# Choice of experts behind both residuals, gated queries inside the row chain, prompt ranks closed on their own, first gather products on both sides of the samples' ranks

### What is the reference?

```python
proj = x @ w_in                      # queries, keys, values, gates of both groups
q_b  = silu(qb)                      # HGRN2 queries, "gated queries"
h_a, C, n, m = _mlstm_scan(q_a, k_a, v_a, i_log, f_log, C0, n0, m0)   # i_log, f_log: the row chain
h_b, S       = _hgrn2_scan(q_b, k_b, v_b, f_log_b, S0)
x = layernorm(ALPHA * x + concat(h_a, h_b) @ w_out)
logits = x @ w_router + b_router
top_v, top_i = top_k(logits, 4)      # choice of experts
gates = softmax(top_v)
# each assignment is put into a row of its expert's block: its rank among the expert's tokens
for expert e: y[rows of e] = swiglu(x[rows of e] @ w_gate[e], x[rows of e] @ w_up[e]) @ w_down[e]
x = layernorm(ALPHA * x + sum(gates * y) + sigmoid(x @ w_ple_gate) * (p @ w_ple_proj))
```

### What does the change do?

The gated queries (`QB` times its sigmoid) are multiplied inside the row chain, ahead of its second scan, and no longer after the chain. The choice of experts for tile 0 stands after the second tile's norm and the samples' statistics, not before the second tile's residual. Each half of a residual is followed by its statistics. ACT copies the keys (`KBt`) before the scale of the second norm, and PE forms the HGRN2 end state (`prompt_states_b`) ahead of the second tile's transposes; the samples' transposes go before the sum of the second tile's router parts. The ranks of the prompt tiles are closed and signalled on their own; DVE makes their one-hot columns before the samples' choice. PE then does the first gather products of the prompt tokens on either side of the samples' ranks, and adds the samples' products afterwards.

```diff
@@ PE
+                last.then_inc(S["rank_mm"], 1)          # end of prompt_ranks
+            def sample_ranks():
+                pe.wait_ge(S["pick_ok"], 3)
                 for j in range(2):
                     rank(2, j, order_b[:, 1, :], pick[:, j, :].unsqueeze(1).to_broadcast([P, 2, NE]), 2 * NE)
...
             pe.wait_ge(S["kbt_ok"], 2)
+            prompt_states_b()
             transpose_normed(1)
             row_stats(2)
             route_parts(1)
-            prompt_states_b()
+            transpose_normed(2)
             route_sum(1)
-            transpose_normed(2)
             prompt_states_a()
             route_parts(2)
             normalisers()
+            prompt_ranks()
             route_sum(2)
-            prompt_ranks()
             sample_rows()
-            sample_ranks()
...
+            def gather_prompt(k, at, bank, c0, w):
+                for i in range(2):
+                    for q in range(3):
+                        mm(ps[:, bank, at * w:(at + 1) * w], xb[:, i, q, k * P:(k + 1) * P], OH[:, i, c0:c0 + w],
+                           start=i == 0 and q == 0, stop=False)
+            def gather_samples(k, at, bank, c0, w):
+                return mm(ps[:, bank, at * w:(at + 1) * w], xb_s[:, k * P:(k + 1) * P], OH[0:3 * NS, 2, c0:c0 + w],
+                          start=False, stop=True)
...
             pe.wait_ge(S["OH_first"], 1)
-            for n in range(2):
-                gather(4 * n, 4, ROW_BANKS[n], 0, 128)
+            gather_prompt(0, 0, ROW_BANKS[0], 0, 128)
+            sample_ranks()
+            gather_prompt(4, 0, ROW_BANKS[1], 0, 128)
+            pe.wait_ge(S["OH_first"], 2)
+            gather_samples(0, 0, ROW_BANKS[0], 0, 128)
+            for k in range(1, 4):
+                gather_prompt(k, k, ROW_BANKS[0], 0, 128)
+                last = gather_samples(k, k, ROW_BANKS[0], 0, 128)
+            last.then_inc(S["rows_mm"], 1)
...
@@ ACT
-            norm_scale(1, 5)
             act.wait_ge(S["turned_mm"], 8)
             for i in range(2):
                 f(KBt[:, i, :], ps[:, KEY_BANKS[i], :], ACT.Copy).then_inc(S["kbt_ok"], 1)
+            norm_scale(1, 5)
...
+            part(1, 1)
             part(2, 0)
-            part(1, 1)
@@ DVE
                     step(nc.vector.memset(fl[:, src], -1.0e30))
+                dve.wait_ge(S["gates_by_act"], 6)
+                tt(QB[:, :, :], QB[:, :, :], T[2][:, :, :], ALU.mult).then_inc(S["mix_ok"], 1)
+                dve.wait_ge(S["mix_ok"], 1)
                 step(nc.vector.tensor_tensor_scan(m, fl, w, -1.0e30, ALU.add, ALU.max))
...
             gate_rows2()
-            dve.wait_ge(S["gates_by_act"], 6)
-            tt(QB[:, :, :], QB[:, :, :], T[2][:, :, :], ALU.mult).then_inc(S["mix_ok"], 1)
-            dve.wait_ge(S["mix_ok"], 1)
             mix(1)
...
                             stt(xs[:, i, c], xs[:, i, c], ALPHA, new, ALU.mult, ALU.add).then_inc(S["r1_ok"], 1)
+                        dve.wait_ge(S["r1_ok"], 2 * i + half + 1)
+                        step(nc.vector.bn_stats(lns[:, i, half, :], xs[:, i, c]))
...
-            top_experts(0)
-            chosen(0)
             mixer_residual(1)
-            norm(1, 5)
+            norm_stats(1, 5)
+            norm_apply(1, 5)
             mixer_residual(2)
             tile_stats(2)
             spread_stats()
+            top_experts(0)
+            chosen(0)
             norm_stats(2, 6)
             norm_apply(2, 6)
             rest_of_samples(0)
             top_experts(1)
             chosen(1)
             rest_of_samples(1)
+            rows_in_blocks(1, 0, 2)
+            one_hot_half(0, 0, 2).then_inc(S["OH_first"], 1)
             top_experts(2)
             chosen(2)
+            rows_in_blocks(2, 2, 3)
...
-            one_hot_half(0).then_inc(S["OH_first"], 1)
+            one_hot_half(0, 2, 3).then_inc(S["OH_first"], 1)
```

More of the change, by code:

```diff
@@ L1104, in rank @@
                 c, rj = P + i * NE, TILES[j][1]
-                mm(ps[:, RANK_BANK, c:c + width], earlier[0:rj, :], rhs, start=j == 0, stop=j == i < 2)
+                return mm(ps[:, RANK_BANK, c:c + width], earlier[0:rj, :], rhs, start=j == 0, stop=j == i < 2)
             def prompt_ranks():
@@ L1112, in prompt_ranks @@
                     for j in range(i + 1):
-                        rank(i, j, order_b[:, 0 if j == i else 1, :], pick[:, j, :], NE)
+                        last = rank(i, j, order_b[:, 0 if j == i else 1, :], pick[:, j, :], NE)
+                last.then_inc(S["rank_mm"], 1)
+            def sample_ranks():
+                pe.wait_ge(S["pick_ok"], 3)
                 for j in range(2):
                     rank(2, j, order_b[:, 1, :], pick[:, j, :].unsqueeze(1).to_broadcast([P, 2, NE]), 2 * NE)
-            def sample_ranks():
-                pe.wait_ge(S["pick_ok"], 3)
                 rank(2, 2, order_b[:, 2, :], pick[0:NS, 2, :], NE)
@@ L1215, in beside_down @@
                     ple_product(p - PLE_PAIR0, k - 1)
+            def gather_prompt(k, at, bank, c0, w):
[6 more added lines that the diff above has]
+                          start=False, stop=True)
             def gather(k0, nk, bank, c0, w):
                 for k in range(k0, k0 + nk):
[L1221 to L1225, removed]
+                    gather_prompt(k, k - k0, bank, c0, w)
+                    last = gather_samples(k, k - k0, bank, c0, w)
                 last.then_inc(S["rows_mm"], 1)
@@ L1407, in _ @@
             pe.wait_ge(S["OH_first"], 1)
-            for n in range(2):
-                gather(4 * n, 4, ROW_BANKS[n], 0, 128)
+            gather_prompt(0, 0, ROW_BANKS[0], 0, 128)
[7 more added lines that the diff above has]
+            last.then_inc(S["rows_mm"], 1)
+            gather_samples(4, 0, ROW_BANKS[1], 0, 128)
+            for k in range(5, KT):
+                gather_prompt(k, k - 4, ROW_BANKS[1], 0, 128)
+                last = gather_samples(k, k - 4, ROW_BANKS[1], 0, 128)
+            last.then_inc(S["rows_mm"], 1)
             for p in range(NPAIR):
@@ L2247, in _ @@
             dve.wait_ge(S["turned_mm"], 7)
-            norm(0, 4)
+            norm_stats(0, 4)
+            norm_apply(0, 4)
             split_bias(1)
@@ L2287, in _, with rows_in_blocks, one_hot_half @@
             rest_of_samples(1)
+            def rows_in_blocks(m, i0, i1):
+                dve.wait_ge(S["rank_mm"], m)
+                step(tt(row_of[:, i0:i1, 0:NE], ps[:, RANK_BANK, P + i0 * NE:P + i1 * NE].rearrange("p (i e) -> p i e", i=i1 - i0),
+                        pick[:, i0:i1, :], ALU.mult))
+                step(ts(row_of[:, i0:i1, 0:NE], row_of[:, i0:i1, 0:NE], -1.0, None, ALU.add))
+            def one_hot_half(half, i0=0, i1=3):
+                return tt(OH[:, i0:i1, half * P:(half + 1) * P].rearrange("p i (e s) -> p i e s", e=2),
+                          rows_iota.unsqueeze(1).unsqueeze(1).to_broadcast([P, i1 - i0, 2, BLK]),
+                          row_of[:, i0:i1, 2 * half:2 * half + 2].unsqueeze(3).to_broadcast([P, i1 - i0, 2, BLK]), ALU.is_equal)
+            rows_in_blocks(1, 0, 2)
+            one_hot_half(0, 0, 2).then_inc(S["OH_first"], 1)
             top_experts(2)
             chosen(2)
[L2291 to L2298, removed]
+            rows_in_blocks(2, 2, 3)
             def one_hot(g):
```

### What did one profiled run look like?

The page is one execution under the profiler, slowest core; times in us unless marked ns, Lnnn a source line. Parts: engine busy times, 40 slices in busy tenths (PEclk is TensorE's granted clock), DMA queues, the critical chain, the costliest instruction groups (busy, mean ns, idle before and its releaser), DMA issues.

```text
span 1197.2 us, 13422 instructions
## 1 busy us (share of the span) xinstructions
PE 1124.3 (94%) x5787; PEld 462.2 (39%) x5787; DVE 399.8 (33%) x622; ACT 208.8 (17%) x389; POOL 63.9 (5%) x71
## 2 busy tenths in 40 slices
PE   7989999899998999898999999999999999999996
PEld 4766774534333332333232323232323333332331
DVE  5756448732222122212222222222222222212213
ACT  2454632411011010101010101011110101020011
POOL 2200252300000000000000000000000000000000
PEclk9989999899999999999999999999999999999998
DMA  9742227789999999999999999999999999999994
GB/s 335 209 154 71 72 90 274 321 322 414 428 427 429 428 426 427 428 428 428 426 427 428 427 427 426 428 426 424 429 426 428 421 427 420 428 429 428 414 420 156
DMA packets 44636, 442.20 MB, mean 369 GB/s; under 512 B 5104, under 2 KB 5536, under 8 KB 18464
## 3 DMA queue, kind: packets, MB, share of 16 engines
q1 hardware_dynamic: 39488, 425.53, 85.3%
q0 software_dynamic: 4864, 15.64, 4.0%
q10 hardware_dynamic: 224, 0.14, 0.0%
HBM read 436.56 MB, written 4.73 MB: 369 GB/s over the span
## 4 chain that ended last, share of the span: by engine, by line
PE 61%; DMA 30%; DVE 6%; issue 1%; ACT 1%; SPq 1%; ACTq 0%; DVEq 0%
PE ps L1284 36%; DMA four<-in_w_up 21%; DMA four<-in_w_gate 7%; PE ps L778 6%; PE ps L1169 3%; PE ps L747 3%; DMA four<-in_w_down 2%; DVE y_s L2359 2%; PE ps L1260 2%; PE ps L1224 1%; PE ps L808 1%; PE ps L1044 1%; DVE h_s L2355 1%; PE ps L1327 1%; PE ps L1173 1%
## 5 line engine op out<-in xcount | busy, mean ns | idle before, releaser
L1284 PE MATMUL ps<-ring,hTe 128*64 128x512 f32 x688 | 207.1, 599 | 5.1 <-issue 5.1
L1284 PE MATMUL ps<-four,xTe 128*64 128x512 f32 x608 | 178.0, 599 | 13.8 <-DMA four<-in_w_up 12.2
L1284 PE MATMUL ps<-ring,xTe 128*64 128x512 f32 x400 | 129.0, 598 | 1.5 <-DMA four<-in_w_gate 1.1
L1284 PE MATMUL ps<-four,xTe1b 128*64 128x512 f32 x352 | 113.9, 609 | 9.3 <-DMA four<-in_w_up 9.3
L1284 PE MATMUL ps<-four,hTe 128*64 128x512 f32 x256 | 106.6, 599 | 0.0
L1284 PEld LDWEIGHTS ps<-ring,hTe 128*64 128x64 f32 x688 | 59.1, 136 | 122.6 <-issue 122.1
L2355 DVE TENSOR_SCALAR h_s<-ps 128x512 f32<-128x512 f32 x32 | 21.8, 683 | 194.5 <-PE ps L1284 194.5
L778 PE MATMUL ps<-xT,ring 128*128 128x288 f32 x320 | 82.9, 416 | 0.9 <-PE ps L778 0.6
L1284 PEld LDWEIGHTS ps<-four,xTe 128*64 128x64 f32 x608 | 50.5, 136 | 80.8 <-issue 80.6
L2327 DVE TENSOR_TENSOR xs<-xs,ps 128x512 f32<-128x512 f32 x56 | 38.5, 688 | 116.7 <-PE ps L1260 116.7
L1284 PE MATMUL ps<-ring,xTe1b 128*64 128x512 f32 x160 | 68.1, 601 | 3.8 <-DMA four<-in_w_gate 2.1
(11 more groups left out here) (453 smaller groups left out, 1136.7 us busy)
## 6 DMA issues: line engine op xcount, KB each, us to landing
four<-in_w_gate SPq DMA_DIRECT2D x44, 2048.0 KB, 17.7
ring<-in_w_down SPq DMA_DIRECT2D x41, 2048.0 KB, 16.3
four<-in_w_up SPq DMA_DIRECT2D x33, 2048.0 KB, 15.6
ring<-in_w_up SPq DMA_DIRECT2D x31, 2048.0 KB, 15.8
ring<-in_w_gate SPq DMA_DIRECT2D x18, 2048.0 KB, 12.6
four<-in_w_down SPq DMA_DIRECT2D x13, 2048.0 KB, 18.6
ring<-in_w_in SPq DMA_DIRECT2D x28, 512.0 KB, 7.5
ring<-in_w_down SPq DMA_DIRECT2D x10, 1024.0 KB, 16.9
```

The lines of the kernel that those rows point to most:

```text
L1284: last = mm(ps[64 * q:64 * q + 64, bank0 + half, :], lhs(k, q), weights(stage, k, q)[:, half * 512:(half + 1) * 512], start=w == 2 and k = ...
```

### What were the times without the change?

| what | value |
|---|---|
| median of 3 runs | 1199.37 us (1198.96 to 1200.55) |
| the profiled execution's own time | 1199.11 us |
| its span in the trace | 1197.2 us |
| PE busy | 1124.3 us (94%) |
| DVE busy | 399.8 us (33%) |
| ACT busy | 208.8 us (17%) |
| moved by DMA | 442.20 MB, mean 369 GB/s |
| mean granted clock of PE | 0.986 of full speed |

### Did it help?

New time over old: 0.9928, so faster.

| | before | after |
|---|---|---|
| median of 5 runs | 1199.37 us | 1190.88 us (1190.27 to 1191.03) |
| ratio, with its 95% interval | | 0.9928 [0.9908, 0.9948] |
| span of the traced execution | 1197.2 us | 1188.8 us |

The kernel became 8.5 us faster.

The account below looks back on a forecast made before the run. PE's program order was taken to bound the kernel ahead of the experts, DMA in the long middle. The terms 2.4 + 1 + 2.5 + 1 = 6.9 us, less about 0.4 for busy DMA, gave 1192.9 us, range 1188.5 to 1197.0.

Parts of the forecast that it names:

- PE's order bounds the kernel up to the first expert product, and what is saved there reaches the end: Ahead of the experts: PE's program order is the limit; savings start the DMA-saturated stretch earlier and reach the end nearly whole.
- The 0.4 us set aside for a busy DMA: In the experts: about 0.4 us of the 6.9 us saving may be lost where DMA is already busy.
- The gated queries' product ends 2.4 us earlier, and PE takes that over: Ahead of the first scan level: the product in the chain ends 2.4 us earlier, shortening PE's 2.77 us gap.
- 1 us of clock comes back: PE's clock averages 0.91 there, 3.4 us lost in 38; with less idling, 1 us is counted back.
- The HGRN2 end state fills PE's second gap, and the second tile's rows come 1.5 us sooner, in all 2.5 us: In PE's 3.24 us wait for the second tile's normalised rows: end-state products fill it, rows come sooner, 2.5 us saved.
- the claim that tile 0's choice of experts delays the samples' norm by under 1 us: At the mixer's end: tile 0's choice, moved later, delays the samples' norm by under 1 us.
- the rival: Samples' chain behind tile 0's choice holds PE longer, clock falls, DMA takes back gain: 1203 us; chance of slower 0.04.
- Gathers around the samples' ranks bring 1 us: Before the first gather, where PE waits 1.30 us for one-hot columns: prompt gathers around the ranks save 1 us.

### Why the prediction came out right, with two steps wrong

The prediction was 1192.9 us, 6.5 less than before; measured were 8.5 less. The main cause is the move of the gated queries into the row chain: with that move alone the kernel took 1194.56 us beside 1199.65, ratio 0.9963 [0.9946, 0.9979], and with the rest of the change alone 1198.04, which can't be told from the kernel before.

- *PE's order bounds the kernel up to the first expert product, and what is saved there reaches the end.* Right in its second half. From the first expert product to the end passed 958.26 us before and 958.38 after, and 958.2 to 959.3 in six variants, however early it came. The 0.4 us set aside for a busy DMA were not needed. The first half does not hold at the end of the mixer: there the changed kernel's chain of waits runs on DVE and ACT, up to the first gather at 224.54 us.
- *The gated queries' product ends 2.4 us earlier, and PE takes that over.* Right: PE's gap ahead of the scan's first level fell from 2.77 to 0.35 us.
- *1 us of clock comes back.* This step failed by its size. Behind the gap the granted clock fell, and the next column tile of the input projection took 6.00 us; without the gap it took 4.15, and 2.87 us came back in all. Five products put into the gap of the kernel before, the queries left where they were, gave 4.15 us too and a granted clock of 1.00, so in the traces it is PE's idling there that let the clock fall. The windows had shown 3.4 us lost in this stretch, and the prediction took less than a third of them with no reason from a row. In times the proof is weaker: that filled gap took 1.6 us off the median, with an interval that holds both 2.9 us and nothing.
- *The HGRN2 end state fills PE's second gap, and the second tile's rows come 1.5 us sooner, in all 2.5 us.* This step failed too. The end state did fill the gap, and the rows came 1.4 us sooner. But the claim that tile 0's choice of experts delays the samples' norm by under 1 us was wrong: its statistics were ready on PE at 213.7 us, and DVE came to them at 216.05. A cast in the choice took 1.46 us and not 0.17, and a subtraction behind it 2.08 and not 0.42, both beside subtractions on GpSimd. PE's gap moved to the samples' rows (2.74 us), and the granted clock averaged 0.66 in the 5 us behind it: so far the rival came about that had the samples' chain hold PE and the clock fall. With only the ranks and first gathers put back together, the reordering was left with 0.4 to 1.2 us between the third tile's output projection and the first expert product. With GpSimd's two subtractions cut to 8 columns both operations were short again, and the first expert product came 3.2 us sooner than in the changed kernel.
- *Gathers around the samples' ranks bring 1 us.* Right in kind: with that part undone the first expert product came 1.5 us later in the trace, of which 0.8 lie in earlier products at a lower clock. PE's wait ahead of the first gather is 1.30 us as before, now for ACT's copy of the samples' rows (`xb_s`).

The two errors nearly cancel, which is luck: 1.9 us too little for the clock, 1.3 to 2.1 too much for the reordering. So the sum by the traces is 2.4 + 2.9 + 1.9 = 7.2 us. Another 1.35 us of the traces' 8.4 lie in the first 18 us, in code that the change doesn't touch, where the same eight products took 5.67 and 4.63 us. In the three variants of the kernel before, whose code up to there is the same, they took 3.60, 3.84 and 5.10 us. So they vary without the change, and the 1.35 us are not shown to be its gain. The times spread as well: the kernel before ran from 1193.01 to 1202.32 us in 31 runs.

The Trainium skill, in "SBUF — State Buffer", section "Who interferes with whom", says that VectorE and GpSimd share one pair of ports to the memory, that a VectorE instruction with two inputs from it contends with a GpSimd instruction that reads it, and that the later one waits. By that rule the samples' subtraction waits for GpSimd's, and the trace agrees: it started at 218.15 us, 0.33 behind a GpSimd subtraction that lasted to 219.95, and ended at 220.23.

### What carries over to other kernels?

An idle gap of an engine whose clock can fall can cost more than its length, here another 2.9 us behind a gap of 2.77: look at the durations of the same instruction behind it, and count the difference to the term. When an operation is moved to where it seems free, lay the timeline of the other engines beside the new place; here two cheap operations of DVE came to lie beside GpSimd's work and on the chain of waits, and cost 2.9 us more. Filling an engine's gap helps only as far as that engine is on the chain. Two errors of opposite sign hide in a sum that fits, and only the split by stretches shows them.

### What did the runs show of the hardware?

A gap of 2.77 us was enough for the granted clock to fall behind it: in the stretch from 62 to 84 us it averaged 0.84 before, 0.77 in the changed kernel with the queries' product put back behind the row chain, and 1.00 in the six traces in which PE was busy there. Behind the gap of 2.74 us ahead of the samples' rows it averaged 0.66 over 5 us, and 1.00 over 3.4 us behind the gap of 1.44 us that was left with GpSimd's subtractions cut short. It also fell without such a gap: in five of the eight traces (before and after among them) the eight products of line 747 that follow eight with only 4 rows of weights took 5.40 us, and 3.70 in the other three. What tells these traces apart was not tried.

DVE's operations beside a GpSimd subtraction stretched to its end: 0.17 to 1.46 us, and 0.42 to 2.08.
